# The mLSTM core of a hybrid decoder step: diagonals, key mask, centring and head evacuation on ScalarE

## What was changed

The three diagonals of each block (`dA`, `dM`, `dW`), the masked sample keys (`kz`), the centring of the heads and the evacuation of the transposed heads go from VectorE to ScalarE, each as one operation a head, a pair or a 128-column block. The sample queries, which were multiplied by a mask of 8 x 64 columns, are copied by their own 8 columns a sequence into room that GpSimd zeroes once. The outputs are no longer divided: the variance is scaled by the squared reciprocal of the denominator, and the reciprocal is folded into the scale and the shift of the norm. In ScalarE's order the sample tokens' root comes behind the last chunk's output copies.

```diff
-    qz = A.take(2, NB, NS)
+    STEP = NS + TS
+    qz_room = A.take(2, NB * STEP)
+    qz = qz_room[:, :, 0:NB * NS].rearrange("p e (b t) -> p e b t", b=NB)
+    qz_own = qz_room.rearrange("p e (b t) -> p e b t", b=NB)[:, :, :, 0:TS]
...
+            pool.memset(qz_room.rearrange("p e n -> p (e n)"), 0.0).then_inc(S["qz_cleared"], 1)
...
         def _(act):
+            def spread_rows(dst, values, n, signal):
+                for h in range(H):
+                    ins = act.activation(dst[0:n, h, 0:n], T["ident"][0:n, 0:n], ACT.Copy, scale=values[:, h:h + 1])
+                ins.then_inc(signal, 1)
+
+            def diag_a(c):
+                n, f = rows(c), FRONT.index(c)
+                if f:
+                    act.wait_ge(S["bcA"], f)
+                spread_rows(dA, a[0:n, c, :], n, S["diagA"])
+
             def stabiliser_exps(c):
...
                 act.activation(floor_[0:n, of(c, c % 2, 2)], mb[0:n, H:2 * H], ACT.Exp, scale=-1.0).then_inc(S["w_en"], 1)
+                if f:
+                    act.wait_ge(S["bcM"], f)
+                spread_rows(dM, mb[0:n, 0:H], n, S["diagM"])
+                if f:
+                    act.wait_ge(S["bcW"], f)
+                act.wait_ge(S["w_en"], f + 1)
+                spread_rows(dW, w_prev[0:n], n, S["diagW"])
...
+            def sample_k(h):
+                if h:
+                    act.wait_ge(S["kv_s"], 2 * NB * h)
+                else:
+                    act.wait_ge(S["kw_twice"], 2)
+                for pair in range(NB // 2):
+                    ins = act.activation(kz[:, pair, :], kw_s[:, h, :], ACT.Copy, scale=T["batch_pairs"][:, pair:pair + 1])
+                ins.then_inc(S["kz"], 1)
...
+                act.activation(rstd[0:n, :], scaled_var[0:n, :], ACT.Sqrt, bias=EPS).then_inc(S["root"], 1)
+
+            def centre(c):
+                n = rows(c)
+                y = of(c, yb, yb_s)
+                oc = o[0:n, c, :].rearrange("p (h e) -> p h e", h=H)
+                act.wait_ge(S["scaled"], BACK.index(c) + 1)
+                for h in range(H):
+                    dst = oc[:, h] if c in LAST else y[0:n, h, 0:DH]
+                    ins = act.activation(dst, y[0:n, h, 0:DH], ACT.Identity, scale=rstd[0:n, h:h + 1], bias=shift[0:n, h:h + 1])
+                ins.then_inc(S["ydone"] if c in LAST else S["centred"], 1)
+
+            def keep_h(c):
+                n = rows(c)
+                for half in range(2):
+                    act.wait_ge(S["yturned"], 2 * BACK.index(c) + half + 1)
+                    for j in range(4):
+                        k = 4 * half + j
+                        ins = act.activation(qT[:, k, c * P:c * P + n], bank[6 + half][:, j * P:j * P + n], ACT.Copy,
+                                             scale=col["mlstm_norm_g"][:, k:k + 1])
+                    ins.then_inc(S["hm"], 1)
+            diag_a(NCH)
+            stabiliser_exps(NCH)
+            diag_a(0)
+            weight_exps(NCH)
+            sample_k(0)
+            stabiliser_exps(0)
+            weight_exps(0)
+            diag_a(1)
+            copy_sample_output(0)
+            for c in range(NCH - 1):
+                copy_output(c)
+                stabiliser_exps(c + 1)
                 root(c)
+                centre(c)
+                sample_k(c + 1)
+                weight_exps(c + 1)
+                if c + 2 < NCH:
+                    diag_a(c + 2)
+                keep_h(c)
+                copy_sample_output(c + 1)
+            copy_output(NCH - 1)
+            root(NCH)
+            centre(NCH)
+            keep_h(NCH)
+            root(NCH - 1)
+            centre(NCH - 1)
+            keep_h(NCH - 1)
...
         def _(dve):
...
-                dve.tensor_tensor(qz, qh_s[:, h].unsqueeze(2).to_broadcast([P, 2, NB, NS]),
-                                  T["batch_cols"].rearrange("p (b t) -> p b t", b=NB).unsqueeze(1).to_broadcast([P, 2, NB, NS]),
-                                  ALU.mult).then_inc(S["qz"], 1)
+                else:
+                    dve.wait_ge(S["qz_cleared"], 1)
+                    dve.wait_ge(S["qh"], 1)
+                dve.tensor_copy(qz_own, qh_s[:, h].rearrange("p e (b t) -> p e b t", b=NB)).then_inc(S["qz"], 1)
...
-                chain.then(dve.reciprocal(den[0:n], den[0:n]))
-                chain.then(dve.tensor_tensor(y[0:n, :, 0:DH], y[0:n, :, 0:DH], bc(den[0:n], n, H, DH), ALU.mult))
+                dve.reciprocal(den[0:n], den[0:n]).then_inc(S["own"], 1)
+                chain.n += 1
...
-                ins.then_inc(S["var"], 1)
+                chain.then(ins)
+                chain.then(dve.tensor_tensor(scaled_var[0:n], mv[0:n, :, 1], den[0:n], ALU.mult))
+                dve.tensor_tensor(scaled_var[0:n], scaled_var[0:n], den[0:n], ALU.mult).then_inc(S["var"], 1)
+
+            def scale(c):
+                n = rows(c)
                 dve.wait_ge(S["root"], BACK.index(c) + 1)
                 chain.then(dve.reciprocal(rstd[0:n, :], rstd[0:n, :]))
+                chain.then(dve.tensor_tensor(rstd[0:n, :], rstd[0:n, :], den[0:n], ALU.mult))
+                dve.scalar_tensor_tensor(out=shift[0:n], in0=mv[0:n, :, 0], scalar=-1.0, in1=rstd[0:n, :],
+                                         op0=ALU.mult, op1=ALU.mult).then_inc(S["scaled"], 1)
+
+            def open_gate(c):
+                n = rows(c)
                 oc = o[0:n, c, :].rearrange("p (h e) -> p h e", h=H)
+                dve.wait_ge(S["centred"], c + 1)
+                dve.tensor_tensor(oc, yb[0:n, :, 0:DH], oc, ALU.mult).then_inc(S["ydone"], 1)
...
             for c in range(NCH - 1):
-                diag_a(c + 1)
                 weighed_scores(c)
                 running_max(c + 1)
                 divide(c)
                 prompt_state(c)
+                scale(c)
                 sample_state(c)
                 state_weights(c + 1)
                 sample_q(c + 1)
-                normalise(c)
+                if c in FIRST:
+                    open_gate(c)
                 mask_and_weigh(c + 1)
-                keep_h(c)
-                sample_k(c + 1)
             weighed_scores(NCH - 1)
             add_odd(H - 1)
             divide(NCH)
             prompt_state(NCH - 1)
+            scale(NCH)
             sample_state(NCH - 1)
-            normalise(NCH)
...
-            keep_h(NCH)
             divide(NCH - 1)
-            normalise(NCH - 1)
-            keep_h(NCH - 1)
+            scale(NCH - 1)
```

More of the change, by code:

```diff
@@ L1075, in mlstm @@
     expo, wkd = A.take(2 * H), A.take(2 * H)
-    den = A.take(H)
+    den, scaled_var, shift = A.take(H), A.take(H), A.take(H)
     stats, mv, rstd = A.take(H, 6), A.take(H, 2), A.take(H)
@@ L1091, in mlstm @@
              "yturned hm qz kz decm dec_done dec_in n_turned n_in n_out n_out_turned n_out_rows n_col ml "
-             "y_s ys_copied kv_s Cs_new v_twice").split()
+             "y_s ys_copied kv_s Cs_new v_twice qz_cleared kw_twice scaled centred").split()
     S = {x: sem("p4_" + x) for x in names}
@@ L1155, in _ @@
         def _(act):
+            def spread_rows(dst, values, n, signal):
[7 more added lines that the diff above has]
+                spread_rows(dA, a[0:n, c, :], n, S["diagA"])
             def stabiliser_exps(c):
-                n = rows(c)
-                act.wait_ge(S["mx"], FRONT.index(c) + 1)
+                n, f = rows(c), FRONT.index(c)
+                act.wait_ge(S["mx"], f + 1)
                 act.activation(w_prev[0:n], u[0:n], ACT.Exp)
                 act.activation(floor_[0:n, of(c, c % 2, 2)], mb[0:n, H:2 * H], ACT.Exp, scale=-1.0).then_inc(S["w_en"], 1)
+                if f:
[5 more added lines that the diff above has]
+                spread_rows(dW, w_prev[0:n], n, S["diagW"])
             def weight_exps(c):
@@ L1174, in copy_sample_output, with copy_output @@
                 act.activation(yb_s[0:NS, h], sample_y[0], ACT.Copy).then_inc(S["ys_copied"], 1)
[L1176 to L1186, removed]
+            def copy_output(c):
                 if c:
@@ L1191, in _, with root @@
                     act.activation(yb[:, h], bank[6 + h % 2][:, 0:NE], ACT.Copy).then_inc(S["ycopied"], 1)
-                if c < NCH - 1:
-                    stabiliser_exps(c + 1)
-                root(c)
-                if c < NCH - 1:
-                    weight_exps(c + 1)
-                    copy_sample_output(c + 1)
+            def root(c):
+                n = rows(c)
+                act.wait_ge(S["var"], BACK.index(c) + 1)
+                act.activation(rstd[0:n, :], scaled_var[0:n, :], ACT.Sqrt, bias=EPS).then_inc(S["root"], 1)
@@ L1204, in _ @@
             n_out_v = nT_out[:, :, H:].rearrange("p e (b h) -> p e b h", b=NB)
[L1206 to L1213, removed]
             def running_max(c):
@@ L1220, in running_max @@
                 mp = m_prev[0:n, 1 if sample else 0, :]
-                ident = mid(T["ident"][0:n, 0:n], H, n, H, n)
                 f = FRONT.index(c)
@@ L1230, in running_max @@
```

(24 more changed lines are left out.)

## The program it belongs to

```python
def step(carry, inp):                      # one chunk of mlstm_chunked
    C, n, m = carry
    qi, ki, vi, ii, fi = inp
    b = jnp.cumsum(fi, axis=-1)
    logD = jnp.where(causal, b[..., :, None] - b[..., None, :] + ii[..., None, :], -jnp.inf)
    m_t = jnp.maximum(b + m[..., None], jnp.max(logD, axis=-1))
    dw = jnp.exp(logD - m_t[..., None])
    w_prev = jnp.exp(b + m[..., None] - m_t)
    sc = jnp.einsum('bhtd,bhsd->bhts', qi, ki) * dw
    num = jnp.einsum('bhts,bhsv->bhtv', sc, vi) + w_prev[..., None] * jnp.einsum('bhtd,bhdv->bhtv', qi, C)
    den = jnp.sum(sc, axis=-1) + w_prev * jnp.einsum('bhtd,bhd->bht', qi, n)
    h = num / jnp.maximum(jnp.abs(den), jnp.exp(-m_t))[..., None]
    m_new = m_t[..., -1]
    wk = jnp.exp(b[..., -1:] - b + ii - m_new[..., None])
    dec = jnp.exp(b[..., -1] + m - m_new)
    C_new = dec[..., None, None] * C + jnp.einsum('bhsd,bhsv->bhdv', ki * wk[..., None], vi)
    n_new = dec[..., None] * n + jnp.einsum('bhs,bhsd->bhd', wk, ki)
    return (C_new, n_new, m_new), h

def head_norm(x, g):                       # EPS = 1e-6
    mu = jnp.mean(x, axis=-1, keepdims=True)
    xc = x - mu
    var = jnp.mean(xc * xc, axis=-1, keepdims=True)
    return xc * lax.rsqrt(var + EPS) * g.astype(jnp.float32)

h_m = head_norm(h_m, mlstm_norm_g).reshape(B, T, W_M) * jax.nn.sigmoid(o_m.astype(f32))
```

## The kernel as it stood

| what | value |
|---|---|
| device time, median of 3 runs | 2374.25 us (2371.93 to 2376.55) |
| profiled execution, span | 2371.0 us |
| busy over the span: TensorE, VectorE, ScalarE, GpSimd | 1812.9, 1522.7, 998.4, 670.3 us |
| the stage of the change | about 449 to 601 us of the span |
| chain that ended last, by engine | DMA 40%, TensorE 14%, ScalarE 7%, VectorE 5% |
| largest line of that chain | the experts' gathers, 40% |

### Its profile

How to read it: one execution, slowest core, us unless ns; L and a number is a source line. 1 busy time by engine, 2 the same in 40 slices (tenths; PEclk the granted TensorE clock), 3 DMA queues, 4 the chain that set the end, 5 groups by cost and what they waited for, 6 DMA issues and landing times.

```text
span 2371.0 us, 29655 instructions
## 1 busy us (share of the span) xinstructions
PE 1812.9 (76%) x10264; PEld 1004.4 (42%) x10264; DVE 1522.7 (64%) x3512; ACT 998.4 (42%) x2544; POOL 670.3 (28%) x608
## 2 busy tenths in 40 slices
PE   7987799887797688888878887766666666666665
PEld 5765786555796445555544343331111111111110
DVE  3137353487354777776788776676766676666754
ACT  3231224121344456555545654445443444343443
POOL 0024000000000443344333344344444344444432
PEclk9998889999898899999999898887666776677766
DMA  4240522232662899999999999999999999999996
GB/s 163 75 125 33 162 66 74 76 132 94 198 201 89 347 415 415 415 415 415 415 408 415 401 416 418 418 418 419 417 421 420 420 414 419 419 418 418 414 410 282
DMA packets 168219, 741.53 MB, mean 313 GB/s; under 512 B 16017, under 2 KB 46805, under 8 KB 94216
## 3 DMA queue, kind: packets, MB, share of 16 engines
q0 software_dynamic: 82944, 604.02, 61.7%
q1 hardware_dynamic: 85128, 135.67, 17.0%
HBM read 719.55 MB, written 16.66 MB: 311 GB/s over the span
## 4 chain that ended last, share of the span: by engine, by line
DMA 40%; PE 14%; ACT 7%; DVE 5%; issue 2%; POOL 0%; ACTq 0%; POOLq 0%; DVEq 0%
DMA lower<-in_experts,upper 40%; PE bank L2379 7%; PE bank L1907 5%; DVE lower L2227 3%; ACT upper L2302 1%; ACT upper L2298 1%; ACT L2295 1%; PE bank L1904 1%; ACT upper L2295 1%; ACT L2281 1%; ACT upper_w_split L1701 0%; DVE upper_w_split L1786 0%; DMA upper<-in_experts,upper 0%; PE bank L2349 0%; ACT lower L1715 0%
## 5 line engine op out<-in xcount | busy, mean ns | idle before, releaser
L2379 PE MATMUL bank<-lower,upper 64*64 64x512 f32 x4016 | 707.5, 789 | 355.4 <-ACT upper L2302 353.4
L2227 DVE SCALAR_TENSOR_TENSOR lower<-lower 128x1024 f32<-128x1024 f32 x502 | 614.7, 1225 | 340.3 <-DMA lower<-in_experts,upper 339.3
L2155 POOL DMA_INDIRECT lower<-in_experts,upper x502 | 549.2, 1094 | 793.5 <-PE bank L2379 761.6
L1907 PEld LDWEIGHTS bank<-upper_x_split,upper_w_split 128*128 128x128 f32 x2688 | 394.0, 202 | 190.8 <-issue 108.9
L1907 PE MATMUL bank<-upper_x_split,upper_w_split 128*128 128x320 f32 (+1 forms) x2688 | 436.5, 318 | 48.8 <-DVE upper_w_split L1786 37.5
L2379 PEld LDWEIGHTS bank<-lower,upper 64*64 64x64 f32 x4016 | 127.6, 158 | 816.5 <-ACT upper L2302 777.9
L2295 ACT ACTIVATE upper<-upper 128x1 f32<-128x1 f32 x576 | 115.6, 201 | 616.0 <-DVE lower L2227 525.9
L2155 POOL DMA_INDIRECT upper<-in_experts,upper x74 | 84.3, 1139 | 706.7 <-DVE upper L2209 568.4
L271 PE MATMUL bank<-upper_w_split,upper_x_split 128*128 128x512 f32 (+1 forms) x912 | 216.7, 400 | 11.5 <-DVE upper_w_split L253 11.1
L2302 ACT ACTIVATE upper<-lower,upper 128x64 f32<-128x64 f32 x576 | 200.4, 348 | 19.1
L271 PEld LDWEIGHTS bank<-upper_w_split,upper_x_split 128*128 128x128 f32 (+1 forms) x912 | 167.5, 185 | 59.6 <-DVE upper_w_split L253 14.5
(11 more groups left out here) (264 smaller groups left out, 1787.4 us busy)
## 6 DMA issues: line engine op xcount, KB each, us to landing
upper<-in_w_in SPq DMA_DIRECT2D x40, 512.0 KB, 3.6
lower<-in_w_pq SPq DMA_DIRECT2D x64, 256.0 KB, 7.3
lower<-in_w_in SPq DMA_DIRECT2D x64, 256.0 KB, 8.4
lower<-in_w_in SPq DMA_DIRECT2D x24, 512.0 KB, 3.6
upper<-in_state_C SPq DMA_DIRECT2D x8, 1024.0 KB, 7.6
out_C_s<-upper SPq DMA_DIRECT2D x16, 512.0 KB, 4.1
lower<-in_experts,upper POOLq DMA_INDIRECT x502, 16.1
lower<-in_x_prompt SPq DMA_DIRECT2D x8, 512.0 KB, 5.5
```

The lines of the kernel that those rows point to most:

```text
L1907: ins = pe.matmul(self.bank(g, j)[:, 0:n], w[:, j * P:(j + 1) * P], self.xs[:, xp, k, 0:n], **flags)
L2155: pool.indirect_dma_start(ring[place(n)], None, I["experts"], bass.IndirectOffsetOnAxis(numbers[:, g, k:k + 1], 0)).then_inc(arrived[place ...
L2227: dve.scalar_tensor_tensor(out=u, in0=u, scalar=1.0, in1=xn2[:, tile_of(g), :], op0=ALU.mult, op1=ALU.mult, accum_out=dots[:, g % 2, k:k + ...
L2379: ins = pe.matmul(sums_of(c)[i][j * QUAD:(j + 1) * QUAD, :], diag[half, n % NDIAG, :], ring[place(n)][half, D + j * GRP:D + (j + 1) * GRP] ...
```

## Measured

Faster: a run takes 0.85% less time than it did.

The changed kernel takes 2353.51 us (median of 4 runs, 2350.69 to 2355.97), the kernel before 2374.2 us (4 runs). The ratio is 0.9915, with a 95% interval of 0.9901 to 0.9929: 20 us less, between 17 and 23.5. The profiled execution took 2350.69 us, its span is 2348.9 us.

What follows compares the result with a forecast made beforehand. VectorE was taken as the loop's busiest engine, TensorE close behind, with VectorE work counting only where TensorE waits. Terms of 7.2 + 2 + 1 + 2.2 + 3 - 1 = 14.4 us less gave 2360 us, range 2353 to 2369.

Steps and rivals of the forecast that it cites:

- the stage's gain reaches the end one for one: mLSTM core, about 449 to 601 us: whatever time it loses was expected to leave the total one for one.
- VectorE's work counts only where TensorE waits for it: In the loop: VectorE busy 27.19, TensorE 23.27 of 29.50 us; work taken from VectorE counts only where TensorE waits.
- The loop: Prompt chunks: shorter TensorE waits for head and scores, less query masking; 3.6 us less in each of two, 2 in the third.
- the division: Output division folded into the norm: 1.2 us out, 0.9 us of small operations back; 1 us less over three chunks.
- The term for the first two blocks: First two chunks, run serially: four 128x128 diagonal operations take 1.28 us on ScalarE against some 0.7; costs 1 us.
- the sample tokens' root: Last chunk: root placed behind the output copies, which had waited for it while TensorE idled 1.76 us; about 2.2 us less.
- 3 us for the rest: At the end: last head loses its division and the sample tokens' head is normalised earlier; 3 us less.
- The way to a slower kernel: All five chunks: ScalarE's fixed-order queue takes over the path, 15.5 us, half paid back, some 2381 us; chance of slower 0.05.

## Afterwards

### Why the prediction was right, and what it undersized

The main cause: centring, the evacuation of the transposed heads and the key mask left VectorE for ScalarE, and with them went the waits in which TensorE stood after each state update. The kernel before with this part alone takes 2365.03 us, its stage 10.6 of the 20.0 us less; with this part alone put back, the changed kernel's stage grows by 8.1 us. The two figures need not agree: both hold some clock (1.8 us gained in the first, about 0.9 lost in the second), and some waits are closed by more than one of the parts, as those of the first two blocks below.

- That the stage's gain reaches the end one for one held: the stage lost 20.0 us, the time 20.7 by the medians.
- That VectorE's work counts only where TensorE waits for it held. VectorE lost 32.8 us of busy time and the stage 20.0. With the three diagonals alone put back VectorE was 8.3 us busier and the stage 0.2 us longer.
- The loop was forecast at 10.2 us (3.6, 3.6 and 2 us for waits and about 1 for the division). Measured are 4.5, 6.3 and 2.8, or 13.6 us. Of the surplus of 3.4 us, 1.8 us is TensorE's clock, which the sum did not have at all. In the second turn of the kernel before, the granted clock fell to 0.54 and 0.58 in two profiles, in the 6 us in which the 2.68 us wait for the head ends, and the turn was 1.82 us longer from there to the next output than the first (1.6 us in the second profile). After the change the clock there was 1.00. The other 1.6 us are sizes: the waits were read right but closed whole. From the key transposes to the next output the turns lost 4.0, 4.0 (the clock apart) and 2.3 us, where 3.6, 3.6 and 2 were forecast, and from the first output to the end of the state updates 0.5 us each, where the forecast had a third of a microsecond for the division.
- The term for the first two blocks, the sample tokens and the first prompt chunk ahead of the loop, had the wrong sign: 1 us was to be lost to slower diagonals, 1.3 us was gained. Four 128x128 diagonals did take 1.26 us on ScalarE against 0.69 on VectorE, but with all diagonals back on VectorE this stretch was 0.25 us longer, not shorter. The slower diagonals did make TensorE's first product wait longer, 0.91 against 0.36 us, but its next wait was shorter by as much (4.12 against 4.73). What was gained is the wait of 1.13 us for the scores ahead of the first output. Moving the key mask is enough for that: with it and the head moved alone the stretch already was 1.1 us shorter. It is not the only way: with these two put back and the rest as changed, the stretch was only 0.26 us longer.
- The last chunk and the end were forecast at 2.2 us for the sample tokens' root, which ScalarE now takes behind the last chunk's output copies, and 3 us for the rest; together they gave 5.0. With the root's order and the query mask put back this piece, where no query mask falls, grew by 1.6 us; that leaves 3.4 us for the rest, by difference.
- Added up: 1.3 + 4.5 + 6.3 + 2.8 + 5.0 = 20.0 us, against 14.4. The difference of 5.6 is the sign of the first blocks (2.3), the clock (1.8) and the sizes in the turns (1.6), less 0.2 at the end. The measured 2353.51 us therefore lies only half a microsecond inside the range of 2353 to 2369. The mechanism was right; that the number stayed in the range is in part luck, for all three misses point the same way.
- The way to a slower kernel, ScalarE's queue taking over at some 2381 us (half of its 15.5 us added to 2374.25 makes 2382), did not come about: in the first turn ScalarE was busy 15.17 of 25.10 us, and its centring was done 6.7 us before it was needed.

Single for single, ScalarE was slower: 2.07 us against 1.38 for centring four heads, 2.14 against 1.28 for the evacuation, 1.71 against 1.22 for the key mask. The Trainium skill, in "Trainium Architecture — The Big Picture", section "The five engines, in one table", lists simple arithmetic as what ScalarE is not for, since VectorE is up to about three times as fast an element. The trace agrees on the direction, by 1.4 to 1.7 times, and the run shows that it did not decide here: an engine with room took longer over work that nobody waited for in the loop. Only at the stage's end does TensorE wait for the centring, 5.0 us, where it had waited 6.0 for VectorE.

The Trainium skill, in "ScalarE: Activation LUTs", section "What ACT_TABLE_LOAD costs", gives 186 ns plus 0.833 ns an element, 93 ns for each pointer operand and an overlap of 93 ns between neighbours. An estimate by that page for four 128x256 centrings with two pointers is 2.06 us; the trace shows 2.07.

What stays open: why the clock fell where it did, so that its 1.8 us are measured but their cause is not shown; and how the gains divide among parts that share a gap. Put back one at a time, the four sets of parts add up to 18.4 us, 3.1 us of it clock in the run with the division back and about 0.9 in the run with the head and the key mask back. Nor does a run show how much a mere earlier place of the same operations in VectorE's own order would have gained.

### What to carry to other kernels

Ask of each operation whether the engine that sets the pace stands waiting for it, and move those to an engine with room, even a slower one; operations in gaps, like the diagonals here, can stay where they are. Then look at the granted clock behind the gaps: the turn whose wait was closed also ran at full clock, worth 1.8 us here beside the wait itself. Do not count on it, since no run shows that the wait had brought the clock down, and a dip in front of a wait costs little.

### What the runs showed of the hardware

The waits just before it do not settle where the granted clock falls. With the division alone put back, waits of TensorE of 1.04, 0.56 and 0.96 us in turn 2 preceded a stretch at 0.50, its lower level of 1.2 GHz. With the head and the key mask alone on ScalarE the same three waits of 1.04, 0.56 and 0.96 us stood in turn 2, and the clock stayed at 1.00; there it fell in the last chunk instead, to 0.57 for 4 us behind a wait of 2.31 us. The place repeats only in part: two profiles of the kernel before have the dip in turn 2 behind the wait of 2.68 us, and one of them has another in turn 1 behind the same wait, where the other kept 1.00.

What a dip costs depends on what follows it. In turn 1 of the kernel before, products that took 5.38 us instead of 3.70 made the turn only 0.3 us longer, because a wait of 1.32 us had stood behind them. With the division put back no such wait followed, and two dips cost 1.4 and 1.7 us, together nearly as much as the division itself (3.2 us).
